# Stick-breaking attention on four keys a partition instead of two

## The chip, the cores and the metric

The kernel runs on all eight cores of one Trainium2 chip; each core computes one of the eight batch entries and exchanges nothing with the others. The time of a run is the device time of the slowest core, in microseconds (us). Engines are named as in the profile: PE is TensorE (matmuls; PEld its weight loads), ACT is ScalarE, DVE is VectorE, POOL is GpSimd, SP is the engine that only issues DMAs here.

## What is computed

Two layers on a stream x of 2048 frames by 1024 channels. Layer 0 is a gated multi-scale pooling mixer. Layer 1 is strictly causal stick-breaking attention (16 heads of 64 channels) against one shared key/value projection. Each layer ends with a gated embedding add. The change touches the attention alone:

```
logits = einsum('bhtd,bhsd->bhts', q, k) * d**-0.5
mask = s_idx < t_idx
log_keep = where(mask, log_sigmoid(-logits), 0.0)
later = cumsum(log_keep, reverse=True) - log_keep          # over the keys s
a = where(mask, exp(log_sigmoid(logits) + later), 0.0)
out = einsum('bhts,bhsd->bhtd', a, v)
```

With E = exp(logit), log_sigmoid(-logit) is -ln(1 + E). A product of factors (1 + E) over neighbouring keys, its one logarithm, a running sum of logarithms over partitions by a matmul with a triangle of ones, and one exponential of that sum give all the weights: with S the keep-probability of everything from the first key of a group on, the weight of a key is its running product minus the one before, times S.

## The kernel before

**Stages.** Layer 0 runs to about 318 us of the span, then the first projections, then the attention from about 350 to 1091 us, then the output projection of layer 1 and its gated add. Heads go in pairs: a pair is a chunk c of 128 channels (NC_ = 8 chunks), so each instruction of the attention holds both heads, 2 x 512 columns wide. The 512 queries of a tile (qt, four of them) are the columns, keys are the partitions.

**Steps.** A step n is one query tile against 256 keys, two keys a partition (par 0 and 1; key 2p + par on partition p). `SEQ` lists the 20 steps of a chunk, `NT` = 160 in all. Step (qt, sk) with j = sk - 2 qt: j = 1 is the later half of the diagonal, where only 256 of the 512 queries see a key (width 2 x 256, 4 steps a chunk); the other 16 of a chunk are 2 x 512 wide.

**The work of a step n.** PE: `pe_qk` (L630, one pair of matmuls for each par, the two heads on the two halves of the array; masks are added by L634) into the one logit buffer, PSUM banks 0 and 1. ACT: `act_e` exponentiates them (L872), par 0 into `E0`, par 1 into `E1`. DVE: `dve_u` makes 1 + E0 (L1108), `dve_p` makes (1 + E1)(1 + E0) in E1 (L1114). ACT: `act_sp` takes the logarithm (L883). PE: `pe_tri` sums it over partitions (L647) into banks 2 and 3. ACT: `act_g` exponentiates the sum (L898) into `gb`. DVE: `dve_as` makes the weights of par 1, (P - 1) * g (L1124), `dve_ae` those of par 0, E0 * g (L1130). PE: `pe_av` multiplies them with the values (L672); `pe_comp` completes the running sum for the next step (L655). At the end of a query tile `dve_y1` multiplies by the gate (L1137).

**What sets the order.** The order on each engine is written out by hand: one loop over n on each engine, in which the parts of steps n, n - 1 and n - 2 are interleaved; engines meet only at semaphores. Between them the projections of the next chunk are filled in: a chunk has 16 "takes" (k, q, v, z for each of four tiles of frames). A take is 8 matmuls of 512 columns (L581; a v take is 32 of 128, L577), for k and q one more for the norm, three passes of 512 columns on ACT (`act_pass1` to `act_pass3`) and one write on DVE (`dve_take`; for v two, L1072 and L1083, since values are stored as differences of neighbouring keys). In chunk 7 the first 16 output projections (`pe_out1`, `dve_out1`) stand in their place, from its seventh step on. SP loads the projection weights of the next chunk; POOL is idle in the attention but for issuing three weight loads.

## Time and profile before

| | us |
|---|---|
| median of three runs (lowest to highest) | 1195.1 (1193.87 to 1197.27) |
| profiled execution, span of the slowest core (core 4) | 1194.8 |
| spans of the other cores | 1185.9 to 1192.4 |
| busy in that span: PE, DVE, ACT, POOL | 1054.0, 939.5, 872.9, 179.5 |
| attention, from the first E to the last gated product | 350 to 1090.6 |

The profile is of one execution on one core. Busy time is the union of an engine's instructions; instructions on DVE and ACT overlap a little in the records, since the next one starts before the recorded end of the one before. PE's busy time contains the latency of its pipeline, so it is not PE at its peak. Idle time of an engine is put down to what released it.

### The profile page before, as it was taken

The numbers are of one execution on the slowest core, as the hardware profiler recorded it, in microseconds if no ns is written. First come the engines' busy times: TensorE is split into PE (matmuls) and PEld (weight loads), VectorE is DVE, ScalarE is ACT, GpSimd is POOL, SyncE is SP. The second block draws the span as 40 slices with busy tenths as digits, with TensorE's granted clock in tenths as the row PEclk, the third lists the DMA queues.
The fourth block names the chain that finished last, engine by engine and source line by source line (L and its number), as shares of the span: only waits on it lengthen the run. The fifth ranks groups of instructions, "written<-read, shape, count | busy, mean of one in ns | idle before, by whom it ended". The sixth has DMA issues, their size and how long they took to land.

```text
span 1194.8 us, 21855 instructions; the slowest of 8 cores (1185.9 to 1194.8 us)
## 1 busy us (share of the span) xinstructions
PE 1054.0 (88%) x5781; PEld 439.3 (37%) x5888; DVE 939.5 (79%) x1212; ACT 872.9 (73%) x1211; POOL 179.5 (15%) x224
## 2 busy tenths in 40 slices
PE   4879999998989988889889889889889887999997
PEld 1324434443444323333333333333333332333443
DVE  3666877433559999999999999999999999896332
ACT  2343322357659999999999999999999998895222
POOL 2004555376400000000000000000000000002335
PEclk9989999999989999999999999999999998899999
DMA  8996666741000010000000000000000006301223
GB/s 158 206 241 155 157 158 154 176 109 18 1 28 1 19 27 10 2 20 18 1 19 18 2 19 10 10 18 10 10 19 10 2 1 106 63 1 45 75 76 115
DMA packets 67334, 68.36 MB, mean 57 GB/s; under 512 B 38672, under 2 KB 55056, under 8 KB 66320
## 3 DMA queue, kind: packets, MB, share of 16 engines
q1 hardware_dynamic: 63040, 44.06, 14.1%
q0 software_dynamic: 3744, 22.55, 10.1%
q8 instruction: 54, 0.88, 0.3%
q14 instruction: 64, 0.52, 0.2%
q10 hardware_dynamic: 432, 0.35, 0.1%
HBM read 66.41 MB, written 16.78 MB: 70 GB/s over the span
## 4 chain that ended last, share of the span: by engine, by line
PE 56%; ACT 18%; issue 13%; DVE 7%; DMA 4%; POOL 1%; ACTq 1%; DVEq 0%; another core or an unknown queue 0%; SPq 0%; POOLq 0%
PE ps L552 8%; ACT E L872 8%; PE ps L506 8%; PE ps L581 7%; PE ps L630 6%; PE ps L647 5%; PE ps L672 5%; ACT spb L883 3%; PE ps L532 3%; PE ps L616 3%; PE ps L634 3%; DMA Win<-a_w_in 3%; ACT lnv L857 2%; PE ps L549 2%; PE ps L577 2%
## 5 line engine op out<-in xcount | busy, mean ns | idle before, releaser
L872 ACT ACTIVATE E<-ps 128x1024 f32<-128x1024 f32 (+1 forms) x320 | 307.2, 960 | 24.6 <-PE ps L634 19.3
L1114 DVE SCALAR_TENSOR_TENSOR E<-E,U 128x1024 f32<-128x1024 f32 (+1 forms) x160 | 178.6, 1116 | 17.4 <-ACT E L872 4.9
L883 ACT ACTIVATE spb<-E 128x1024 bf16<-128x1024 f32 (+1 forms) x160 | 159.9, 999 | 6.5 <-DVE E L1114 5.8
L630 PE MATMUL ps<-QT,KT 64*128 64x512 bf16 (+1 forms) x640 | 119.9, 366 | 47.7 <-ACT E L872 40.9
L506 PE MATMUL ps<-xh,Win 128*128 128x512 bf16 x502 | 121.7, 395 | 13.5 <-DVE xh L988 9.4
L672 PE MATMUL ps<-ab,Vt 128*64 128x512 bf16 (+1 forms) x704 | 124.3, 365 | 1.0 <-DVE ab L1130 0.7
L647 PE MATMUL ps<-spb,cstb 128*128 128x256 bf16 (+1 forms) x377 | 87.5, 326 | 29.8 <-ACT spb L883 20.3
L1108 DVE TENSOR_SCALAR U<-E 128x1024 f32<-128x1024 f32 (+1 forms) x160 | 101.3, 633 | 2.8 <-ACT E L872 2.8
L366 POOL DMA_DIRECT2D xh<-b_w_out x1 | 0.6, 570 | 676.0 <-PE ps L581 676.0
L389 POOL TENSOR_SCALAR wsb<-wst,vecs_sb 128x256 bf16<-128x256 f32 x128 | 79.8, 627 | 138.9 <-DMA wst<-w_kv 102.8
L1124 DVE SCALAR_TENSOR_TENSOR ab<-E,gb_y 128x1024 bf16<-128x1024 f32 x67 | 82.0, 1224 | 9.1 <-ACT gb_y L898 6.0
L630 PEld LDWEIGHTS ps<-QT,KT 64*128 64x128 bf16 x640 | 35.9, 93 | 138.0 <-issue 132.9
L577 PE MATMUL ps<-wsl_v,xh 128*128 128x128 bf16 x1024 | 83.6, 220 | 1.2 <-ACT lnv L851 1.2
L1124 DVE SCALAR_TENSOR_TENSOR ab<-E,gb 128x1024 bf16<-128x1024 f32 (+1 forms) x80 | 80.5, 1007 | 5.2 <-ACT gb L898 2.9
L506 PEld LDWEIGHTS ps<-xh,Win 128*128 128x128 bf16 x512 | 51.1, 100 | 82.7 <-issue 27.9
L1130 DVE TENSOR_TENSOR ab<-E,gb_y 128x1024 bf16<-128x1024 f32 x67 | 81.5, 1216 | 0.0
L1130 DVE TENSOR_TENSOR ab<-E,gb 128x1024 bf16<-128x1024 f32 (+1 forms) x80 | 80.2, 1002 | 0.0
L785 ACT ACTIVATE ubuf<-ps 128x512 f32<-128x512 f32 x32 | 19.1, 597 | 79.8 <-PE ps L506 63.2
L898 ACT ACTIVATE gb_y<-ps 128x1024 f32<-128x1024 f32 x67 | 69.9, 1043 | 7.5 <-PE ps L647 5.9
L577 PEld LDWEIGHTS ps<-wsl_v,xh 128*128 128x128 bf16 x1024 | 64.4, 98 | 26.9 <-issue 17.0
L655 PE MATMUL ps<-spb,cstb 128*128 128x512 bf16 (+1 forms) x249 | 68.6, 355 | 3.6 <-ACT gb_y L898 2.1
L581 PE MATMUL ps<-xh,wsl_k 128*128 128x512 bf16 x240 | 67.7, 386 | 4.3 <-DVE QT L1101 2.3
(102 smaller groups left out, 1741.2 us busy)
## 6 DMA issues: line engine op xcount, KB each, us to landing
wst<-w_kv SPq DMA_DIRECT2D x64, 128.0 KB, 3.7
wst<-b_w_in SPq DMA_DIRECT2D x64, 128.0 KB, 3.2
outT<-xT_sb SPq DMA_DIRECT2D x32, 256.0 KB, 2.5
xT_sb<-xT POOLq DMA_DIRECT2D x3, 2048.0 KB, 53.7
Win<-a_w_in POOLq DMA_DIRECT2D x8, 512.0 KB, 20.2
xT_sb<-xT SPq DMA_DIRECT2D x4, 512.0 KB, 9.9
Wout<-a_w_out POOLq DMA_DIRECT2D x1, 2048.0 KB, 47.4
Wgate<-ple_gate_w POOLq DMA_DIRECT2D x1, 2048.0 KB, 76.2
```

What stands on the lines that cost most here:

```text
L506: ins = e.matmul(ps[:, k % 4, :], Win[:, c, kc, z, :], xh[:, kc, :], start=(kc == 0), stop=(kc == NC_ - 1))
L577: ins = e.matmul(ps[:, b, bk * 128:(bk + 1) * 128], xh1[:, kc, v_keys(4 * tt + bk)], wsl['v'][:, kc, :], start=(kc == 0), stop=(kc == NC_ ...
L581: ins = e.matmul(ps[:, b, :], wsl[nm][:, kc, :], xh1[:, kc, tt * TT:(tt + 1) * TT], start=(kc == 0), stop=(kc == NC_ - 1))
L630: ins = e.matmul(ps[:, h, lo:TT], KT2[c % 2][p0:p0 + 64, sk * 256 + par:sk * 256 + 256:2], QT2[c % 2][p0:p0 + 64, qt * TT + lo:(qt + 1) * ...
L647: ins = e.matmul(ps[:, 2 + h, a:b], tri, spb[n % 2][:, h, a:b], start=(j == 1), stop=True, skip_group_check=True)
L672: ins = e.matmul(ps[p0:p0 + 64, 4, a:b], Vt2[c % 2][:, 2 * sk + par, p0:p0 + 64], ab[par][:, h, a:b], start=(j == 1 and par == 1), stop=(s ...
L872: e.activation(out=dst[:, :, lo:TT], in_=ps[:, 0:2, lo:TT], func=AF.Exp).then_inc(a_e, 1)
L883: e.activation(out=spb[n % 2][:, :, lo:TT], in_=E1[n % 2][:, :, lo:TT], func=AF.Ln).then_inc(a_sp, 1)
L1108: e.tensor_scalar(U0[:, :, lo:TT], E0[n % 3][:, :, lo:TT], 1.0, 1.0, ALU.add, ALU.mult).then_inc(v_u, 1)
L1114: e.scalar_tensor_tensor(E1[n % 2][:, :, lo:TT], E1[n % 2][:, :, lo:TT], 1.0, U0[:, :, lo:TT], ALU.add, ALU.mult).then_inc(v_p, 1)
L1124: e.scalar_tensor_tensor(ab[1][:, :, lo:TT], E1[n % 2][:, :, lo:TT], -1.0, gbuf(n)[:, :, lo:TT], ALU.add, ALU.mult).then_inc(v_as, 1)
L1130: e.tensor_tensor(ab[0][:, :, lo:TT], E0[n % 3][:, :, lo:TT], gbuf(n)[:, :, lo:TT], ALU.mult).then_inc(v_ae, 1)
```

## The change

A step is now one query tile against 512 keys, four keys a partition (k = 0 to 3, key 4p + k), so there are 10 steps a chunk and `NT` = 80. Off the diagonal (6 of 10 steps) a step is 2 x 512 columns wide; on the diagonal (4 of 10) the layout is 2 x 256 + 256 = 768 columns, since the first 256 queries see only the first 256 keys, and both heads of that corner share one 256-column block, on partitions 0 to 63 and 64 to 127.

For each step ACT makes four E (`act_e`, into slots of `Wa` or `Wb`); DVE makes 1 + E of slot 0 in place and then three products in place (`dve_u`, `dve_p`), so that the slots hold the running products; one logarithm of slot 3 (`act_sp`), one sum (`pe_tri`), one exponential (`act_g`); then all four weights by two DVE instructions on two slots each, (P - 1) * g (`dve_s`, 2 x 1024 or 2 x 768 elements a partition). The values are now running differences over four keys, written by a copy on ACT (`act_vc`, 384 columns), one subtraction on DVE and a copy on POOL (`pool_v3`); SP copies a part of them to the upper partitions for the diagonal (`sp_va`, 32 DMAs of 32 KB). `pe_carry` takes the place of `pe_comp`. To make room, the last 12 of the 32 tiles of x (3.1 MB) are written to DRAM after layer 0 (wait `d_xs` in `act_e` and `act_g`) and read back after the last weights (wait `d_xr` in `dve_out1`, from output tile 20 on). The fills go into numbered places, up to 7 in a step; a take is three places.

```diff
-SEQ = [(qt, sk) for qt in range(NTT) for sk in range(2 * qt + 1, -1, -1)]
+SEQ = [(qt, kb) for qt in range(NTT) for kb in range(qt, -1, -1)]
+WD, WF = 768, 1024
+def step_slots(n):
+    c, qt, kb, diag, w = step_info(n)
+    if not diag:
+        return (0, 1, 2, 3, 4, 5, 6)
+    return (0, 1, 2, 4, 5) if qt % 2 == 0 else (0, 1, 3, 5)
+O0 = (NC_ - 1) * NP + 14
 # SP
+        e.wait_ge(g_xadd, 32)
+        e.dma_start(out=xscr, in_=x_end).then_inc(d_xs, 16)
...
+        e.wait_ge(v_s1, NT)
+        e.wait_ge(v_s2, NT)
+        e.dma_start(out=x_end, in_=xscr).then_inc(d_xr, 16)
 # PE
         for n in range(NT + 2):
-            if n >= 2:
-                pe_comp(e, n - 2)
-            pe_fill(e, n, 0)
+            pe_place(e, n, 0)
             if n < NT:
                 pe_qk(e, n, 1)
-            pe_fill(e, n, 1)
-            t, _, _ = fill_step(n - 1)
-            if t in stat_at:
-                pe_stat(e, t)
             if 1 <= n <= NT:
                 pe_tri(e, n - 1)
+            pe_place(e, n, 1)
+            if n < NT:
+                pe_qk(e, n, 2)
             if n >= 2:
-                pe_av(e, n - 2, 1)
+                pe_av23(e, n - 2)
+            pe_place(e, n, 2)
+            if 1 <= n <= NT:
+                pe_carry(e, n - 1)
+            pe_place(e, n, 3)
+            if n < NT:
+                pe_qk(e, n, 3)
+            pe_place(e, n, 4)
+            pe_place(e, n, 5)
+            if 1 <= n <= NT:
+                pe_av01(e, n - 1)
             if n + 1 < NT:
                 pe_qk(e, n + 1, 0)
-            if n >= 2:
-                pe_av(e, n - 2, 0)
-            pe_fill(e, n, 2)
+            pe_place(e, n, 6)
 # ACT
+            act_place(e, n, 0)
             if n < NT:
                 act_e(e, n, 0)
+            act_place(e, n, 1)
             if 1 <= n <= NT:
                 act_sp(e, n - 1)
             if n < NT:
                 act_e(e, n, 1)
+            act_place(e, n, 2)
+            if 1 <= n <= NT:
+                act_g(e, n - 1)
+            if n < NT:
+                act_e(e, n, 2)
+            act_place(e, n, 3)
+            act_place(e, n, 4)
+            if n < NT:
+                act_e(e, n, 3)
+            act_place(e, n, 5)
+            act_place(e, n, 6)
 # DVE
-        for n in range(NT + 4):
+        for n in range(NT + 2):
             if 1 <= n <= NT:
-                dve_p(e, n - 1)
...
+                dve_p(e, n - 1, 3)
+            dve_place(e, n, 0)
             if n < NT:
                 dve_u(e, n)
+            dve_place(e, n, 1)
+            if n >= 2:
+                dve_s(e, n - 2, 2)
+            dve_place(e, n, 2)
+            if n < NT:
+                dve_p(e, n, 1)
+            dve_place(e, n, 3)
+            if n >= 2 and SEQ[(n - 2) % NS][1] == 0:
+                dve_y1(e, n - 2)
+            if 1 <= n <= NT:
+                dve_s(e, n - 1, 1)
+            dve_place(e, n, 4)
+            if n < NT:
+                dve_p(e, n, 2)
+            dve_place(e, n, 5)
+            dve_place(e, n, 6)
...
+    def dve_p(e, n, k):
+        w = step_info(n)[4]
+        W = Wk[n % 2]
+        e.wait_ge(a_e, 4 * n + k + 1)
...
+        e.scalar_tensor_tensor(W[:, k, 0:w], W[:, k, 0:w], 1.0, W[:, k - 1, 0:w],
+                               ALU.add, ALU.mult).then_inc(v_p, 1)
+    def dve_s(e, n, k):
...
+        e.scalar_tensor_tensor(ab[:, at:at + 2, 0:w], Wk[n % 2][:, at:at + 2, 0:w], -1.0,
+                               gb[n % 2][:, 0:w].unsqueeze(1).broadcast_to([128, 2, w]), ALU.add, ALU.mult).then_inc(v_s1 if k == 1 else v_s2, 1)
```

How this moves instructions is seen best in the last query tile of chunk 6. On DVE before, two neighbouring steps of 256 keys, with the write of a z take and the first half of that of a v take between them (E and U are the tiles of `dve_p` and `dve_u`, `ab` the weights):

```order
L1108 TENSOR_SCALAR U_83<-E_1_79 128x1024
L1114 SCALAR_TENSOR_TENSOR E_0_81<-E_0_81,U_83 128x1024
L1124 SCALAR_TENSOR_TENSOR ab_98<-E_1_82,gb_w 128x1024
L1095 TENSOR_TENSOR y_95<-ps,lnv_49 128x512
L1130 TENSOR_TENSOR ab_97<-E_0_78,gb_w 128x1024
L1108 TENSOR_SCALAR U_83<-E_2_80 128x1024
L1114 SCALAR_TENSOR_TENSOR E_1_82<-E_1_82,U_83 128x1024
L1124 SCALAR_TENSOR_TENSOR ab_98<-E_0_81,gb 128x1024
L1072 CAST Vt_94<-ps 128x2x128
L1130 TENSOR_TENSOR ab_97<-E_1_79,gb 128x1024
```

On DVE now, one step of 512 keys in the same tile, from its 1 + E to its last product (Wb belongs to this step, Wa to the one before):

```order
L1205 TENSOR_SCALAR Wb<-Wb 128x1024
L1227 SCALAR_TENSOR_TENSOR ab<-Wb,gb_99 128x2048
L1183 TENSOR_TENSOR Vt_90<-ps,vtmp 128x384
L1216 SCALAR_TENSOR_TENSOR Wb<-Wb 128x1024
L1227 SCALAR_TENSOR_TENSOR ab<-Wa,gb_98 128x2048
L1216 SCALAR_TENSOR_TENSOR Wb<-Wb 128x1024 x2
```

Eight instructions of two steps have become six, two of them of 2048 elements; the product of slot 3 now stands directly behind the one it reads (the x2), where before the product stood directly behind 1 + E.

On PE before, the same stretch, one step of 256 keys (L630 logits, L647 sum, L672 values, L655 completion, L577 a v take):

```order
L577 MATMUL ps<-wsl_v,xh_88 128x128 x5
L630 MATMUL ps<-QT_91,KT_89 128x512 x2
L577 MATMUL ps<-wsl_v,xh_88 128x128 x5
L647 MATMUL ps<-spb_100,cstb 128x512 x2
L672 MATMUL ps<-ab_98,Vt_93 64x512 x2
L630 MATMUL ps<-QT_91,KT_89 128x512 x2
L672 MATMUL ps<-ab_97,Vt_93 64x512 x2
L577 MATMUL ps<-wsl_v,xh_88 128x128 x6
L655 MATMUL ps<-spb_100,cstb 128x512 x2
```

On PE now, from the carry of the step before to the next step's sum (L668 logits, L704 sum, L721 carry, L746 values of slots 0 and 1, L615 a v take):

```order
L721 MATMUL ps<-spb_94,cstb 128x512 x2
L615 MATMUL ps<-wsl_v,xh_84 128x128 x5
L668 MATMUL ps<-QT_87,KT_85 128x512 x2
L615 MATMUL ps<-wsl_v,xh_84 128x128 x11
L746 MATMUL ps<-ab,Vt_89 64x512 x4
L668 MATMUL ps<-QT_87,KT_85 128x512 x2
L615 MATMUL ps<-wsl_v,xh_84 128x128 x11
L668 MATMUL ps<-QT_87,KT_85 128x512 x2
L704 MATMUL ps<-spb_93,cstb 128x512 x2
```

The sum and the carry come once for 512 keys, and the first logits of a step (the L668 directly behind L746) now stand behind the value products of two slots, which wait for a `dve_s` of 2048 elements; before, the logits of par 0 stood between the value products of par 1 and those of par 0.

## Rows read from the trace of the kernel before

**Rows 1.** Page, part 1: busy us, share of the span and instructions of each engine
```profile
PE 1054.0 (88%) x5781; PEld 439.3 (37%) x5888; DVE 939.5 (79%) x1212; ACT 872.9 (73%) x1211; POOL 179.5 (15%) x224
```

**Rows 2.** Windows: us from the start, length, busy time per engine, PEclk, DMA
```profile
400.00:947.00 547.00, 484.91 (x3010) 197.81 (x3061) 524.81 (x623) 523.95 (x699) 0.00 (x0) 1.00 0.05 13
996.20:1090.60 94.40, 83.25 (x402) 27.75 (x408) 89.02 (x105) 77.59 (x92) 1.44 (x3) 0.93 0.31 54
1004.00:1008.00 4.00, 2.75 (x20) 1.23 (x22) 3.31 (x5) 2.94 (x5) 0.00 (x0) 1.00 0.99 152
1012.00:1016.00 4.00, 3.33 (x13) 0.91 (x12) 3.69 (x5) 3.44 (x5) 0.00 (x0) 0.50 0.90 139
```

**Rows 3.** Waits of VectorE, 400 to 947 us: who waited, for whom, us, times, longest
```profile
DVE ab L1124 <- ACT gb_y L898: 4.7, 15, 0.4
```

**Rows 4.** Groups by line and shape, VectorE, whole span: busy us, mean ns, idle before
```profile
L1114 DVE SCALAR_TENSOR_TENSOR E<-E,U 128x1024 f32<-128x1024 f32 x128 | 156.5, 1222 | 11.1 <-ACT E L872 1.5 <-DVE U L1108 0.2
L1108 DVE TENSOR_SCALAR U<-E 128x1024 f32<-128x1024 f32 x128 | 87.9, 686 | 2.1 <-ACT E L872 2.1
...
L1114 DVE SCALAR_TENSOR_TENSOR E<-E,U 128x512 f32<-128x512 f32 x32 | 22.1, 692 | 6.3 <-ACT E L872 3.4
...
L1108 DVE TENSOR_SCALAR U<-E 128x512 f32<-128x512 f32 x32 | 13.5, 421 | 0.7 <-ACT E L872 0.7
L1083 DVE TENSOR_TENSOR Vt<-ps,Vt 128x256 bf16<-128x256 f32 x32 | 13.4, 419 | 0.4
L1072 DVE CAST Vt<-ps 128x256 bf16<-128x256 f32 x32 | 13.3, 417 | 0.0
```

**Rows 5.** Groups by line and shape, ScalarE, whole span
```profile
L872 ACT ACTIVATE E<-ps 128x1024 f32<-128x1024 f32 x256 | 266.9, 1043 | 19.2 <-PE ps L634 13.9 <-PE ps L630 4.4 <-issue 0.3
L883 ACT ACTIVATE spb<-E 128x1024 bf16<-128x1024 f32 x128 | 139.7, 1091 | 6.5 <-DVE E L1114 5.8
...
L872 ACT ACTIVATE E<-ps 128x512 f32<-128x512 f32 x64 | 40.2, 629 | 5.4 <-PE ps L634 5.4
```

**Rows 6.** Timeline of VectorE, attention of chunk 7: start, us, instruction, idle before
```profile
1000.60 0.69 DVE L1108 TENSOR_SCALAR U<-E 128x1024 f32<-128x1024 f32 x1
1001.39 1.23 DVE L1114 SCALAR_TENSOR_TENSOR E<-E,U 128x1024 f32<-128x1024 f32 x1
...
1068.22 1.21 DVE L1114 SCALAR_TENSOR_TENSOR E<-E,U 128x1024 f32<-128x1024 f32 x1
1069.35 1.22 DVE L1124 SCALAR_TENSOR_TENSOR ab<-E,gb_w 128x1024 bf16<-128x1024 f32 x1
```

**Rows 7.** Timeline of all engines at the end of attention
```profile
1082.04 1.21 DVE L1114 SCALAR_TENSOR_TENSOR E<-E,U 128x1024 f32<-128x1024 f32 x1
...
1083.40 1.06 ACT L883 ACTIVATE spb<-E 128x1024 bf16<-128x1024 f32 x1 [1.30 <-DVE E L1114]
...
1084.70 0.59 PE L647 MATMUL ps<-spb,cstb 128*128 128x512 bf16 x2 [0.80 <-ACT spb L883]
...
1085.50 1.03 ACT L898 ACTIVATE gb_w<-ps 128x1024 f32<-128x1024 f32 x1 [1.05 <-PE ps L647]
...
1086.77 1.23 DVE L1124 SCALAR_TENSOR_TENSOR ab<-E,gb_w 128x1024 bf16<-128x1024 f32 x1 [0.65 <-ACT gb_w L898]
...
1088.14 0.41 PE L672 MATMUL ps<-ab,Vt 128*64 128x512 bf16 x2 [0.23 <-DVE ab L1124]
```

**Rows 8.** Timeline of all engines at the start of attention
```profile
349.49 0.39 PE L634 MATMUL ps<-cstb 128*128 128x256 bf16 x2
...
349.98 0.60 ACT L872 ACTIVATE E<-ps 128x512 f32<-128x512 f32 x1 [1.71 <-PE ps L634]
350.68 0.43 DVE L1108 TENSOR_SCALAR U<-E 128x512 f32<-128x512 f32 x1 [0.70 <-ACT E L872]
```

**Rows 9.** Timeline of GpSimd: the last add of layer 0
```profile
316.48 1.52 POOL L398 TENSOR_TENSOR xT_sb<-xT_sb,ubuf 128x512 f32<-128x512 f32 x1 [0.85 <-DVE ubuf L1061]
```

**Rows 10.** Page, part 6: the output DMAs, KB each, us to landing
```profile
outT<-xT_sb SPq DMA_DIRECT2D x32, 256.0 KB, 2.5
```

More of the change, by code:

```diff
@@ L205, in build_program @@
     a1 = [at[0]]
[L206 to L208 removed]
+    Wa = sb("Wa", [128, 4, WF], F32, a1)
+    W0 = Wa[:, 0, :]
+    ab = sb("ab", [128, 4, WF], BF16, a1)
     at_wsl = a1[0]
@@ L363, in pool_program @@
                 pool_pload(e, 0, tt + 2)
+        for t in range(len(TAKES)):
+            if t in V_AT:
+                pool_v3(e, t)
         e.wait_ge(p_f, len(TAKES))
@@ new lines, in pe_tri, with pe_carry @@
+        ins.then_inc(p_cum, 1)
+    def pe_carry(e, n):
+        c, qt, kb, diag, w = step_info(n)
+        if kb == 0:
+            return
+        e.wait_ge(a_g, n + 1)
+        sp = spb[n % 2]
+        if diag:
+            for h in range(2):
+                bh = sp[:, 0:256] if h == 0 else sp[:, TT:WD]
+                e.matmul(ps[:, 2 + h, 256:TT], ones, bh, start=True, stop=True, skip_group_check=True)
+                e.matmul(ps[:, 2 + h, 0:256], (ones_h0, ones_h1)[h], sp[:, 256:TT], start=False, stop=True, skip_group_check=True)
+            return
+        for h in range(2):
+            e.matmul(ps[:, 2 + h, :], comp, sp[:, h * TT:(h + 1) * TT], start=False, stop=True, skip_group_check=True)
@@ new lines, in act_vc, with act_e @@
+    def act_vc(e, t):
+        i = V_AT[t]
+        e.wait_ge(p_f, t + 1)
+        if i >= 1:
+            e.wait_ge(g_v3, i)
+            e.wait_ge(v_f, max(s for s in V_AT if s < t) + 1)
+        e.activation(out=vtmp[:], in_=ps[:, take_bank(t), 128:TT].rearrange("p (k n) -> p k n", n=128), func=AF.Copy).then_inc(a_vc, 1)
+    def act_e(e, n, k):
+        w = step_info(n)[4]
+        e.wait_ge(p_qk, 4 * n + k + 1)
+        if n == 0 and k == 0:
+            e.wait_ge(v_xh, 2 * NC_ * NTT)
+        if n == 1 and k == 0:
+            e.wait_ge(d_xs, 16)
+        if n >= 2:
+            e.wait_ge(v_s1 if k <= 1 else v_s2, n - 1)
+        dst = Wk[n % 2][:, k, 0:w]
+        e.activation(out=dst, in_=psf[:, 0:w], func=AF.Exp).then_inc(a_e, 1)
```

468 lines of the change are left out of this document (243 added, 225 removed).

## The prediction

> **What bounds the kernel now.** I read the page's busy shares first, then the windows, then the waits, then the groups by shape and two timelines. Over the whole span PE is the busiest engine [rows 1], but that mixes three stages, and its busy time holds the latency of its pipeline. The change touches only the attention, so that stage decides. The window from 400 to 947 us is six chunks of it, 91.2 us each. There DVE is busy for 524.8 of 547.0 us (96%) and ACT for 523.9 (96%), PE for 484.9 (89%), at a granted clock of 1.00 [rows 2]. So two engines are nearly full at once: to relieve one of them alone buys at most what the other still waits for. DVE's idle time is 22.2 us in six chunks, 3.7 us in each; the longest named part of it is waiting for ACT's second exponential, 4.7 us in 15 waits [rows 3]. DVE is the engine to count, since the change takes work from ACT and PE but hardly from DVE.
>
> **How long a DVE instruction occupies the engine.** The product of 1024 elements is recorded with 1222 ns, that of 512 with 692 ns [rows 4]: 1.035 ns an element and a rest. But its follower starts 1.13 us after it [rows 6], so what it takes from the engine is its record less 0.085 us; I use that for every instruction. One that reads what its direct predecessor wrote starts later: 0.79 us after a 1 + E of 0.69 us [rows 6], where 0.60 would do, so 0.19 us more.
>
> **The DVE sum.** By that slope 768 elements are recorded with 957 ns, 1536 with 1752 and 2048 with 2282; 1 + E goes from 686 (1024) and 421 (512) to 553 ns for 768 [rows 4]. I take the slope to hold for 2048, since it is what 512 and 1024 give; the broadcast read of gb is not in this trace. Its price is bounded below at nothing (the products read two inputs at the same rate) and above, if it halved the rate, at twice the time, to which I come below.
>
> Before, a wide step of 256 keys takes 0.60 + 3 x 1.137 = 4.01 us of DVE, a narrow one 0.336 + 3 x 0.607 = 2.16; a chunk 16 x 4.01 + 4 x 2.16 = 72.8. After, a wide step of 512 keys takes 0.60 + 3 x 1.137 + 2 x 2.197 = 8.41, a diagonal one 0.468 + 3 x 0.872 + 2 x 1.667 = 6.42; a chunk 6 x 8.41 + 4 x 6.42 = 76.1. That is 3.3 us **more**: half of the 1 + E go, the cheapest instructions, but each partition of four keys has three products where two pairs had two. The values give 0.8 back: four times two writes of 0.42 us (L1083 [rows 4], and L1072 by its size) become four of 384 elements, 0.55. The other writes (12 takes, 4 gate products) stay at 10.1. So a chunk goes from 85.6 to 88.1 us of occupied DVE, +2.5.
>
> Before, 91.2 less 85.6 leaves 5.6 us a chunk for dependent starts and waits. After, only the product of slot 3 stands directly behind its source, in about 6 of 10 steps (a take lies between in the rest): 1.1 us. So a chunk lasts 88.1 + 1.1 + w = 89.2 + w, where w is what DVE still waits in a chunk. The change gains if w is below 2.0, and loses if it is above. **This w decides the case.**
>
> **The waits of the new order.** ACT's load falls: 20 logarithms and 20 sums' exponentials become 10 and 10. At 1043 ns for 1024 columns and 629 for 512 [rows 5] the E cost the same as before (8 chunks x 36,864 columns in both), and half of the logarithms (1091 ns each [rows 5]) and of the exponentials of the sum goes, about 19 us a chunk, less 4 copies of 384 columns (about 0.5 each). ACT is then some three quarters busy and is no bound by its sum. PE sheds half of its sums and completions and gains small diagonal matmuls; it is no bound either. What remains are two loops through three engines, with lengths from the trace:
>
> (a) From the last product to the weights: at the end of the attention, with nothing in between, the product ends at 1083.25, the logarithm starts at 1083.40, its sum at 1084.70, the exponential at 1085.50 and the weights at 1086.77 [rows 7]: 3.52 us. In the new order DVE has 1 + E, the weights of slots 2 and 3 of the step before and one product to do meanwhile: 3.85 us among wide steps, but 3.45 to 2.92 next to diagonal ones. By the order of a chunk the shortfalls are 0.6 once, 0.2 twice and 0.07 twice, 1.1 us.
>
> (b) From the weights of slots 0 and 1 to the next step's 1 + E: PE starts 0.14 us after DVE [rows 7], four value matmuls go in two overlapping pairs (a pair 0.41 [rows 7], of which 0.21 keeps the next one back), the logits follow with 0.39 (with masks 0.72), ACT starts 0.10 after PE and DVE 0.10 after ACT [rows 8]: 2.20 us for a wide next step, 2.33 for a diagonal one. DVE has two products meanwhile: 2.38 us in a wide step, no wait, but 1.85 in a diagonal one. So after each of the four diagonal steps it waits 0.35 to 0.48 us, 1.5 a chunk.
>
> To these come the takes: two passes on ACT directly behind each other last 1.2 us and delay the first E of a step in about a quarter of the six cases, 0.6 to 0.7 us each, about 1.1; and a write in place 6 can come before its pass has ended, about 0.7. Against them the writes of takes on DVE (0.6 us each) lie in the waits of (a) and (b) about half the time, -1.3. Sum: w = 1.1 + 1.5 + 1.1 + 0.7 - 1.3 = 3.1; I take **3.0**, and 1.2 to 5 as its bounds: the low end where the takes cover nearly all of (a) and (b), the high end where they cover nothing and each cross-engine start costs 0.05 us more. A chunk is then 92.2 us, +1.0; seven chunks +7.0.
>
> **Chunk 7.** It has output projections in place of takes; 996.2 to 1090.6 us before, 89.0 of 94.4 busy [rows 2]. DVE's sum grows by 3.3, less 0.6 for one output fewer (15, not 16, stand inside). There PE had little to do until the fills began, and its clock fell: PE busy for 2.75 of 4 us at 1.00, then 0.50 eight us later [rows 2], that is 1.2 GHz. The new order has no fills for the first 14 places, two and a half steps or some 20 us, about as long as before, so I expect the same fall and the same wait of DVE for it. Together +2.5.
>
> **Edges, costed at nothing or nearly.** The first step needs four E of 768 columns, each behind its logits, before anything else can go on; before, smaller ones. DVE idles some 6 to 7 us in both. The 3.1 MB that go to DRAM start after the last add of layer 0, at 318.0 [rows 9], and are waited for by the first E of step 1, some 38 us later. An output DMA of 256 KB lands in 2.5 us [rows 10]; twelve of them one after the other would be 30 us, and at the 152 GB/s of the window from 1004 us [rows 2] it is 21. Both fit. The way back starts with the last weights and is needed about 28 us later; it fits too, and if not, it costs 2 us. POOL and SP carry 32 small copies each, with several steps of time; they cost nothing unless they are over 5 us late. Edges: 0, with +1 and -1 as bounds.
>
> **Sum:** 1194.8 (the profiled span, which stands 0.3 below the median) + 7.0 + 2.5 = 1204.3 us; as a formula, 1180.3 + 8 w.
>
> **The rivals.**
>
> *The waits vanish (faster).* For it: ACT and PE both get about a fifth of a chunk free, and DVE's only sizeable waits were on ACT [rows 3]. With w = 1 the formula gives 1188.3. Against it: (b) runs through PE and is not shortened by an idle ACT. It needs w under 1.36 to be faster by more than 0.3%. Chance 0.20.
>
> *Fixed costs weigh more (faster).* 24 DVE instructions a chunk go. If each cost its full recorded rest, 692 - 512 x 1.035 = 162 ns, and not 162 - 85 = 77 as the starts show, they would give 24 x 0.085 = 2.0 us a chunk more, 16 in all: 1188. The starts in [rows 6] speak against it. Chance 0.05. The Trainium skill, "VectorE: DVE Perf Modes", section "The TRN2 errata", has it so: a two-input fp32 instruction lasts (N + 151) / 0.96 ns, and many small tiles pay the fixed part each time; by it the sum is that 1188. The trace agrees with the duration (1222 against 1224 ns), but not with each follower paying all of it.
>
> *Nothing measurable.* w between 1.36 and 2.26: 1191 to 1198. Chance 0.20.
>
> *PE's clock falls inside the chunks (slower).* Where v takes are the fills, a wide step gives PE some 4.8 us of work in 9.7, by the matmul times above. In chunk 7 it fell from 1.00 to 0.50 after a stretch with 2.75 of 4 us recorded busy [rows 2]. Should it fall once in each of the seven other chunks, with 3 us of DVE waiting each, it is 1204 + 21 = 1225. It decides from one fall in every other chunk on. Chance 0.08. The Trainium skill, "TensorE: Matmul & The Clock Gate", section "HAM oscillation", warns of this: an engine that waits in every round can be throttled in every round. The trace agrees for chunk 7 only.
>
> *The doubled weights are not what they say.* If the zero-step read of gb halved the rate, 20 instructions a chunk would each cost 2 us more, over 300 us in all. Chance 0.02.
>
> **How the numbers follow.** The forecast's own case, w from 2.26 to 5, 1198 to 1220, has 0.45. Faster by over 0.3% (3.6 us, about what a measurement of this kernel can tell from no change): 0.20 + 0.05 = 0.25. Within: 0.20. Slower: 0.45 + 0.08 + 0.02 = 0.55. The range reaches from w = 1.2 (1190) to 1219; it leaves out about a tenth on each side.
>
> **What would show it.** In the changed trace: `dve_s` at 2.28 us for 2048 elements and its follower 2.20 after it; ACT busy share in the attention near 75%, DVE 95 to 97%; a chunk of 92 us; DVE idle before 1 + E of the steps after diagonal ones, released by ACT's E, and before the weights of slots 0 and 1, released by `gb`; PE's clock at 1.00 outside chunk 7. Wrong it is if DVE waits less than 2 us a chunk, if the long instruction departs from the slope, or if the clock or the DRAM trips show up as waits.

## The result, and the profile after

The changed kernel takes **1316.2 us** (median of three runs, 1311.3 the shortest) beside 1195.8 for the kernel before: ratio 1.0996, interval 1.097 to 1.1023. It is slower by 120 us, where 9.5 were forecast. A fourth run took 1378.9 us at a lower clock on four of its cores; such slow runs of any kernel stand outside all medians, ratios and times here.

First the page of after, from parts 1 and 2:

```profile
PE 1081.9 (82%) x6032; PEld 462.9 (35%) x6032; DVE 961.7 (73%) x1020; ACT 775.3 (59%) x1083; POOL 197.5 (15%) x256
...
PEclk9989999999899889999998989898998996898999
```

ACT is busy for 98 us less than in [rows 1], DVE for 22 us more, and the span grew by 120. Some 20 us are thus work of DVE, as forecast; the rest is time in which DVE waits. Where it lies, the start of each chunk's first 1 + E tells. Six chunks from the second to the seventh last 104.7 to 108.2 us (91.3 to 91.5 before), the first 106.3 (97.0), and chunk 7 with its tail 113.9 (94.3). Together that is 98 + 20 = 118 of the 120 us.

The windows of after, on the slowest core (columns as in [rows 2]):

```profile
400.00:1060.00 660.00, 521.90 (x3300) 225.09 (x3300) 559.81 (x497) 472.22 (x627) 17.99 (x24) 0.94 0.05 12
...
1095.00:1105.00 10.00, 8.87 (x34) 2.26 (x34) 8.37 (x7) 5.41 (x8) 0.28 (x1) 0.51 0.92 150
1105.00:1115.00 10.00, 6.84 (x30) 2.14 (x29) 7.07 (x7) 4.68 (x6) 1.05 (x2) 0.50 0.98 168
1115.00:1125.00 10.00, 7.85 (x35) 2.42 (x33) 7.35 (x7) 5.64 (x6) 0.00 (x0) 0.50 0.90 185
1125.00:1135.00 10.00, 9.76 (x50) 3.70 (x51) 7.08 (x7) 4.70 (x6) 0.00 (x0) 0.78 0.00 0
```

DVE is busy for 85% of the first window where it was busy for 96% [rows 2]. In a chunk of 106.2 us that is 90.1 busy and 16.1 idle; before, 87.5 busy and 3.7 idle. So DVE's work grew by 2.6 us a chunk, and its waits by 12.4. PE is idle too (79% busy, before 89%), and ACT (72%). **Three engines wait for each other**, and PE's granted clock, 1.00 before, is 0.94. The other lines are the start of chunk 7, to which I come back.

The DVE groups by shape in that window:

```profile
L1227 DVE SCALAR_TENSOR_TENSOR ab<-Wb,gb 128x2048 bf16<-128x2048 f32 x37 | 85.1, 2299 | 11.5 <-ACT gb L999 11.5
...
L1205 DVE TENSOR_SCALAR Wa<-Wa 128x768 f32<-128x768 f32 x13 | 7.3, 560 | 18.3 <-ACT Wa L981 18.3
L1205 DVE TENSOR_SCALAR Wb<-Wb 128x768 f32<-128x768 f32 x12 | 6.7, 560 | 8.5 <-ACT Wb L981 8.5
```

The slope of [rows 4] holds for 2048 elements (2282 ns forecast, 2299 measured, and 2286 on the other half of the steps), also with gb read twice over, and the follower starts 2.20 us later, as forecast. L1205 is 1 + E, and 768 elements mark a diagonal step. What DVE, PE and ACT wait for in the same window (us in total, times, longest):

```profile
DVE ab L1227 <- ACT gb L999: 29.6, 26, 2.1
DVE Wa L1205 <- ACT Wa L981: 26.1, 18, 2.1
DVE Wb L1205 <- ACT Wb L981: 17.4, 17, 2.4
DVE KT L1200 <- ACT lnv L937: 7.4, 6, 1.7
DVE y L1235 <- PE ps L754: 5.0, 6, 1.1
...
```
```profile
PE ps L704 <- ACT spb L988: 40.1, 26, 1.9
PE ps L746 <- DVE ab L1227: 21.0, 32, 1.2
PE ps L673 <- ACT Wa L981: 20.6, 23, 1.7
...
```
```profile
ACT Wa L981 <- PE ps L668: 27.9, 32, 2.0
...
```

In the kernel before, between 400 and 947 us, PE's largest waits are these:

```profile
PE ps L630 <- ACT E L872: 30.7, 67, 0.8
...
```

No wait of PE for another engine is longer than 0.8 us there. Now the longest are of 1 to 2 us, and those for the logarithm (L704) last 1.5 us in the mean. The first three lines of DVE are the loops (a) and (b) of the prediction: (a), before the weights, 4.8 us in a chunk (29.6 over 6.2 chunks; 1.1 forecast), (b), before 1 + E, 7.0 (43.5 over 6.2 chunks; 1.5 and 1.1 for the takes forecast). The writes of takes wait for 2.0 (0.7), and the gate products (L1235), which had no term, for 1.0.

The waits of (b) don't lie only where they were forecast. The prediction put 1.5 us of them before the four steps that follow a diagonal one. In the mean of chunks 1 to 6 these four have 3.2 us, and 3.9 lie elsewhere: 1.3 before the first step of a chunk, 1.7 before the diagonal step of the last query tile and 0.8 before (2, 0). The 25 diagonal steps alone have 26.8 of the 43.5 us (18.3 and 8.5 in the lines above).

How (b) comes about, the timeline shows for the weights of the last step of a chunk, with the diagonal steps (0, 0) and (1, 1) of the next one behind it (start, length, in brackets the idle time before and its releaser):

```profile
673.54 2.29 DVE L1227 SCALAR_TENSOR_TENSOR ab<-Wb,gb 128x2048 bf16<-128x2048 f32 x1 [0.76 <-ACT gb L999]
...
675.75 0.69 DVE L1193 TENSOR_TENSOR y<-ps,lnv 128x512 bf16<-128x512 f32 x1
676.35 2.01 DVE L1216 SCALAR_TENSOR_TENSOR Wa<-Wa 128x768 f32<-128x768 f32 x2
...
676.58 0.38 PE L632 MATMUL ps<-sqk,cstb 128*128 128x512 bf16 x1 [1.17 <-DVE y L1193]
...
677.17 0.62 PE L746 MATMUL ps<-ab,Vt 128*64 128x512 bf16 x4
...
677.72 0.30 PE L673 MATMUL ps<-QT,KT 64*128 64x256 bf16 x2
...
678.86 0.81 ACT L981 ACTIVATE Wb<-ps 128x768 f32<-128x768 f32 x1 [0.43 <-PE ps L680]
...
680.13 0.56 DVE L1205 TENSOR_SCALAR Wb<-Wb 128x768 f32<-128x768 f32 x1 [1.77 <-ACT Wb L981]
```

The weights are done at 675.8, but PE doesn't multiply them with the values until 677.17: in its queue the norm matmul of a take (L632) stands ahead, with five matmuls of a v take behind it, and the norm matmul waits for the write of the take before (L1193), which stands behind the weights on DVE. Then the four value products, the logits, the masks and the E follow, and DVE, through with its two products at 678.36, waits 1.77 us. The bare path from the start of the logits to the E is 1.14 us for a diagonal step (677.72 to 678.86), where the prediction had 0.82.

Over chunks 1 to 6 the mean from the end of such weights to the E whose logits stand behind them on PE is 3.39 us if that E is of a diagonal step and 1.85 if of a wide one, where the prediction had 1.38 and 1.06. The shortest are 3.03 and 1.26: the path to a diagonal step was taken too short by over 1.6 us every time.

In two of the four diagonal steps of a chunk it is not PE that is late but ACT. In the stretch below the masks of the next step end at 732.45, and its E starts 1.76 us later, behind the second and third pass of a take, of which the second had waited 1.18 us for its norm matmul (L632), behind these logits in PE's queue:

```profile
732.07 0.38 PE L680 MATMUL ps<-cstb 128*128 128x512 bf16 x1
...
732.98 0.60 ACT L931 ACTIVATE lnv<-ps 128x512 f32<-128x512 f32 x1 [1.18 <-PE ps L632]
...
734.21 0.79 ACT L981 ACTIVATE Wa<-ps 128x768 f32<-128x768 f32 x1
...
735.10 0.56 DVE L1205 TENSOR_SCALAR Wa<-Wa 128x768 f32<-128x768 f32 x1 [1.67 <-ACT Wa L981]
```

From the last product to the weights (a) it is 6.0 us in diagonal and 5.6 in wide steps, against 3.52 for the bare chain [rows 7] and at most 3.85 of other work that DVE was expected to have meanwhile.

In a stretch in which PE waits for the logarithm, its clock is seen to fall:

```profile
658.89 1.01 PE L704 MATMUL ps<-spb,cstb 128*128 128x512 bf16 x2 [1.49 <-ACT spb L988]
```
```profile
654.00:658.00 4.00, 2.35 (x24) 1.16 (x21) 4.00 (x6) 2.93 (x5) 0.57 (x1) 1.00 0.14 20
658.00:662.00 4.00, 3.10 (x10) 0.73 (x10) 4.00 (x5) 3.11 (x4) 0.19 (x1) 0.57 0.12 45
```

After a stretch with 2.35 of 4 us recorded busy, the granted clock is 0.57, and the sum of two matmuls takes 1.01 us, not 0.59 as in [rows 7].

### The profile page after: what moved, and what is told of

The parts are those of the page before. It is cut to its first block, busy times and chain, and to the rows that moved or that the text cites. A ratio compares the mean times of both kernels' runs of the same rounds, so it can differ in the third digit from the quotient of the medians.

```text
span 1315.3 us, 21233 instructions; the slowest of 8 cores (1304.5 to 1315.3 us)
## 1 busy us (share of the span) xinstructions
PE 1081.9 (82%) x6032; PEld 462.9 (35%) x6032; DVE 961.7 (73%) x1020; ACT 775.3 (59%) x1083; POOL 197.5 (15%) x256
## 4 chain that ended last, share of the span: by engine, by line
PE 53%; DVE 17%; issue 13%; ACT 12%; DMA 3%; DVEq 1%; POOL 1%; ACTq 1%; SPq 0%; POOLq 0%
DVE ab L1227 9%; PE ps L619 9%; PE ps L590 8%; PE ps L544 7%; PE ps L570 3%; PE ps L657 3%; PE ps L746 3%; PE ps L668 3%; DMA Win<-a_w_in 3%; ACT Wb L981 3%; ACT Wa L981 2%; ACT spb L988 2%; PE ps L587 2%; PE ps L751 2%; PE ps L753 2%
## 5 line engine op out<-in xcount | busy, mean ns | idle before, releaser
L981 ACT ACTIVATE Wa<-ps 128x1024 f32<-128x1024 f32 (+1 forms) x160 | 149.7, 936 | 82.9 <-PE ps L668 40.4
L981 ACT ACTIVATE Wb<-ps 128x1024 f32<-128x1024 f32 (+1 forms) x160 | 149.8, 936 | 79.4 <-PE ps L680 42.4
L1227 DVE SCALAR_TENSOR_TENSOR ab<-Wa,gb 128x2048 bf16<-128x2048 f32 (+1 forms) x80 | 165.7, 2072 | 19.8 <-ACT gb L999 19.6
L1227 DVE SCALAR_TENSOR_TENSOR ab<-Wb,gb 128x2048 bf16<-128x2048 f32 (+1 forms) x80 | 166.3, 2079 | 15.7 <-ACT gb L999 15.7
L1216 DVE SCALAR_TENSOR_TENSOR Wa<-Wa 128x1024 f32<-128x1024 f32 (+1 forms) x120 | 133.6, 1114 | 8.1 <-ACT Wa L981 5.5
L1216 DVE SCALAR_TENSOR_TENSOR Wb<-Wb 128x1024 f32<-128x1024 f32 (+1 forms) x120 | 133.6, 1113 | 7.7 <-ACT Wb L981 4.9
L411 POOL CAST Vt<-vtmp 128x128 bf16<-128x128 f32 x32 | 21.5, 673 | 743.5 <-ACT vtmp L967 743.5
L668 PE MATMUL ps<-QT,KT 64*128 64x512 bf16 x384 | 82.9, 423 | 29.5 <-ACT Wa L981 15.0
L422 POOL TENSOR_SCALAR wsb<-wst,vecs_sb 128x256 bf16<-128x256 f32 x128 | 76.2, 598 | 135.9 <-DMA wst<-w_kv 99.6
L746 PE MATMUL ps<-ab,Vt 128*64 128x512 bf16 x384 | 65.7, 421 | 31.5 <-DVE ab L1227 31.2
L615 PE MATMUL ps<-wsl_v,xh 128*128 128x128 bf16 x1024 | 83.3, 224 | 0.2 <-issue 0.2
L615 PEld LDWEIGHTS ps<-wsl_v,xh 128*128 128x128 bf16 x1024 | 70.2, 115 | 28.4 <-issue 15.9
L999 ACT ACTIVATE gb<-ps 128x1024 f32<-128x1024 f32 (+1 forms) x80 | 74.8, 935 | 4.5 <-DVE ab L1227 1.8
L704 PE MATMUL ps<-spb,cstb 128*128 128x512 bf16 x96 | 30.6, 402 | 52.2 <-ACT spb L988 51.6
L619 PE MATMUL ps<-xh,wsl_z 128*128 128x512 bf16 x256 | 73.1, 404 | 0.0
L619 PE MATMUL ps<-xh,wsl_q 128*128 128x512 bf16 x256 | 71.6, 393 | 0.0
## 6 DMA issues: line engine op xcount, KB each, us to landing
xscr<-xT_sb SPq DMA_DIRECT2D x1, 3072.0 KB, 10.6
xT_sb<-xscr SPq DMA_DIRECT2D x1, 3072.0 KB, 12.4
```

The lines of the kernel that those rows point to most:

```text
L422: e.tensor_scalar(wsb[r % RD][:], wst[r % RD][:], vecs[:, g:g + 1], 1.0, ALU.mult, ALU.mult).then_inc(g_w, 1)
L615: ins = e.matmul(ps[:, b, bk * 128:(bk + 1) * 128], xh1[:, kc, tt * TT + bk:(tt + 1) * TT:4], wsl['v'][:, kc, :], start=(kc == 0), stop=(k ...
L619: ins = e.matmul(ps[:, b, :], wsl[nm][:, kc, :], xh1[:, kc, tt * TT:(tt + 1) * TT], start=(kc == 0), stop=(kc == NC_ - 1))
L668: ins = e.matmul(ps[:, bank + h, :], KT[p0:p0 + 64, k0 + k:k0 + TT:4], QT[p0:p0 + 64, q0:q0 + TT], start=start, stop=True, skip_group_chec ...
L746: ins = e.matmul(ps[p0:p0 + 64, 4, :], V[:, 4 * kb + k, p0:p0 + 64], ab[:, k, h * TT:(h + 1) * TT], start=False, stop=end, skip_group_chec ...
L981: e.activation(out=dst, in_=psf[:, 0:w], func=AF.Exp).then_inc(a_e, 1)
```

## Experiments

**The theory** (in-order loops): DVE's sum is as forecast, and what costs the time is what stands ahead of the critical instruction in PE's and ACT's queues: value products and norm matmuls ahead of the next logits, the sum (waiting for the logarithm) ahead of a fill and of the third and fourth logits, passes of takes ahead of an E. The loops share instructions, so they lengthen each other. **Rivals**: DVE's work itself sets the pace (then removing DVE work returns all of it); PE's clock is the cause and not the effect (then holding it up returns the time); the takes are too much for the new places.

**1. Only the order.** Three edits that move instructions and remove none, alone and together.

```diff
# PE: logits ahead of the value products
-            if 1 <= n <= NT:
-                pe_av01(e, n - 1)
             if n + 1 < NT:
                 pe_qk(e, n + 1, 0)
+            if 1 <= n <= NT:
+                pe_av01(e, n - 1)
```

> The changed kernel with one move: on PE the first logits of step n+1 stand ahead of the value products of slots 0 and 1 of step n-1, not behind them. Theory L (loops through PE's and ACT's in-order queues set the pace; DVE waits 43 us for the first E in 660 us of the changed trace): these waits shrink to a few us, the run loses 20 to 50 us of its 1316, and DVE's idle time before 1 + E goes. Theory K (PE's clock, granted 0.95 on average, makes everything late): under 8 us. Theory D (DVE's own occupancy is the bound): nothing.

```diff
# PE: the fill ahead of the sum
+            pe_place(e, n, 1)
             if 1 <= n <= NT:
                 pe_tri(e, n - 1)
-            pe_place(e, n, 1)
```

> The changed kernel with one move: on PE the fill of place 1 stands ahead of the running sum, which waits for ScalarE's logarithm, not behind it. PE's trace shows 40 us of waiting there in 660 us. Theory L: PE spends the fill (0.4 to 0.7 us) in that wait and the third logits of the step come that much earlier; 10 to 35 us less than 1316. Theory K: under 8 us, and the clock rises a little since PE waits less in one piece. Theory D: nothing.

```diff
# ACT: a pass behind the first E
-            act_place(e, n, 0)
             if n < NT:
                 act_e(e, n, 0)
+            act_place(e, n, 0)
```

> The changed kernel with one move: ScalarE's passes of place 0 stand behind the first E of the step, not ahead of it. Theory L: a pass there waits for PE's fill of place 6, which comes after the logits that the E needs; 5 to 20 us less. Theory K: under 5 us.

All three together:

> The changed kernel with three moves at once: first logits of the next step ahead of the value products (alone: 24 us less), the fill of place 1 ahead of the sum (alone: 8 to 10 less, with the clock down from 0.95 to 0.94), and ScalarE's passes of place 0 behind the first E instead of ahead. Theory L: they add up and more, since each loop left is the next to bind: 45 to 75 us less than 1316. Theory K: they add up to 30 at most, since less waiting in PE's way also makes no more work for it.

| | us | ratio to before, interval | us against the change |
|---|---|---|---|
| the change | 1316.2 | 1.0996 (1.097 to 1.1023) | |
| logits first | 1291.2 | 1.0802 (1.0776 to 1.0828) | -25 |
| fill before the sum | 1308.2 | 1.0937 (1.0882 to 1.0992) | -8 |
| pass behind E | 1309.7 | 1.0961 (1.0939 to 1.0982) | -7 |
| all three | 1266.4 | 1.0585 (1.0559 to 1.0612) | -50 |

The intervals of the second and the third move overlap that of the change, so neither is clear by itself; the first and all three together are. The three alone add up to 40 us, together they give 50; the difference of 10 is no larger than what these intervals leave open. That the loops hand the wait to each other is better seen in the waits of DVE, between 400 and 1060 us of "logits first", of "fill before the sum" and of "pass behind E":

```profile
DVE ab L1227 <- ACT gb L999: 28.7, 27, 1.6
DVE Wa L1205 <- ACT Wa L981: 22.8, 12, 2.5
DVE Wb L1205 <- ACT Wb L981: 9.0, 10, 1.5
```
```profile
DVE Wa L1205 <- ACT Wa L981: 28.0, 18, 2.2
DVE Wb L1205 <- ACT Wb L981: 27.8, 18, 2.8
DVE ab L1227 <- ACT gb L999: 11.3, 25, 0.8
```

```profile
DVE KT L1200 <- ACT lnv L937: 14.8, 12, 1.7
DVE Wb L1205 <- ACT Wb L981: 12.5, 17, 1.8
DVE QT L1200 <- ACT lnv L937: 9.8, 12, 0.9
...
DVE Wa L1205 <- ACT Wa L981: 9.0, 9, 1.4
...
```

With the logits first, the waits before 1 + E fall from 43.5 to 31.8 us, where the expectation had a few us, and those before the weights stay. With the fill first (the sum then finds its logarithm) the waits before the weights fall from 29.6 to 11.3, and those before 1 + E rise to 55.8: PE comes later to the logits, and its clock in the chunks is also lower (0.91 for 0.94), so the two can't be told apart there. With the pass behind the first E, the waits before 1 + E halve, from 43.5 to 21.5 us, and those of the two diagonal steps that ACT had held (1.3 and 1.7 us above) fall to 0.12 and 0.15. Yet a chunk still lasts 106.0 us, for 106.2: the writes of the takes now wait for 25.3 us, for 12.7 before the move, and the gate products for 12.7, for 6.0. This is the handing over at its plainest.

**2. Is it DVE?** Only slots 0 and 2 get weights, and PE takes these for 1 and 3 as well: two weights of four are left out, half of each long DVE instruction. That is some 19 us of DVE a chunk, about 150 in all (6 x 2 x 1.06 + 4 x 2 x 0.80 us a chunk). Once in the change, once with the three moves and the zeros of experiment 3.

```diff
-        e.scalar_tensor_tensor(ab[:, at:at + 2, 0:w], Wk[n % 2][:, at:at + 2, 0:w], -1.0,
-                               gb[n % 2][:, 0:w].unsqueeze(1).broadcast_to([128, 2, w]), ALU.add, ALU.mult)
+        e.scalar_tensor_tensor(ab[:, at, 0:w], Wk[n % 2][:, at, 0:w], -1.0,
+                               gb[n % 2][:, 0:w], ALU.add, ALU.mult)
```

> The changed kernel in which only slots 0 and 2 get weights (half of each weights instruction of VectorE; PE multiplies slot 0's and slot 2's twice), so half of the weights are left out. VectorE's occupancy falls by 19 us a chunk. Theory D: a chunk falls by all of it, 106 to 87 us, total 150 less. Theory L: the loop from one last product over logarithm, sum, two E and their logits to the next holds no weights and is 9 us or more in a wide step, so a chunk falls by less, 8 to 13 us, total 60 to 110 less. Theory K: in between.

> The three moves and the matmuls by zeros (1257 us), with weights for slots 0 and 2 only (half of each weights instruction; half of the weights left out): VectorE's occupancy is 19 us a chunk less. In the changed order this gave 56 of 150 us. If the moves have made VectorE the bound, it gives 100 us or more here; if the loops without weights in them are next, 40 to 90: 1167 to 1217.

Measured 1260.1 us (1.0542, 1.052 to 1.0564) and 1223.3 (1.0246, 1.023 to 1.0263): 56 and 34 us of the 150 come back. That is less than any of the expectations had, the theory's own included (60 and 40 at the least). The window of the first, and its longest waits (the lines are shifted by 1):

```profile
400.00:1040.00 640.00, 530.07 (x3412) 231.16 (x3410) 464.27 (x515) 486.56 (x649) 14.51 (x26) 0.95 0.05 12
```
```profile
DVE ab L1228 <- ACT gb L1000: 38.8, 29, 2.1
...
DVE Wb L1206 <- ACT Wb L982: 24.8, 26, 1.8
DVE Wb L1217 <- ACT Wb L982: 24.6, 27, 2.1
```

DVE, now 73% busy, waits at the same places, and for E inside a step too (L1217). With a fifth of its work gone, no engine is full, and the kernel is still slower than the one before. So DVE's work alone does not set the pace of the change; it is one link of the loops.

**3. Is it the clock?** Four matmuls of 512 columns by a block of zeros go into the sum's bank ahead of the wait for the logarithm, so that PE works where it would wait; the values don't change.

```diff
# in pe_tri
+        if n >= 1:
+            e.wait_ge(a_g, n)
+            for i in range(4):
+                e.matmul(ps[:, 2, :], zeros, cstb[:, 0:TT], start=False, stop=True, skip_group_check=True)
         e.wait_ge(a_sp, n + 1)
```

> The changed kernel with four matmuls of 512 columns by a block of zeros added to the sum bank, ahead of PE's wait for the logarithm, in each step; the result stays the same. They take 0.86 us of PE, where it waits 1.5 us in the trace. The run with thinned takes (clock 0.82, 26 us slower than the change) says that PE's clock is a large part. Theory K: the clock rises from 0.95 to 0.98 or more and 15 to 50 us go. Theory L alone: the added work delays PE where the wait is short, 0 to 15 us more.

> The three moves and the matmuls by zeros together. Both theories: the least time of all so far. If the clock is 0.99 or more and VectorE's waits are still over 5 us a chunk, what is left is theory L; I expect 1215 to 1245 us.

In the change, the cores' clock rises from about 0.951 to 0.970 (0.94 to 0.97 between 400 and 1040 us), and the time is 1311.2 us (1.0974, 1.0952 to 1.0997): 5 us less, where the two intervals overlap, and a chunk lasts 106.0 us, for 106.2. With the three moves the clock is 0.985, as before the change, and the time 1257.2 (1.0519, 1.0502 to 1.0535), 9 us less than the moves alone, but more than the 1215 to 1245 expected. The zeros are work on PE themselves, so 5 and 9 us are what they return net, and in the change's own order the clock was not held up fully. The moves raise the clock too (to 0.98 between 400 and 1040 us), but they do not work through it: at nearly the same clock, the moves take 1266.4 us and the zeros alone 1311.2. So of the 120 us the clock is a small part. The window of the kernel with moves and zeros (the mended kernel from here on), and its waits of DVE between 400 and 1040 us:

```profile
400.00:1040.00 640.00, 571.61 (x3709) 249.69 (x3708) 587.48 (x522) 492.67 (x658) 18.92 (x26) 1.00 0.05 12
```
```profile
DVE ab L1232 <- ACT gb L1004: 13.8, 20, 1.3
DVE KT L1205 <- PE ps L681: 5.6, 6, 0.9
DVE QT L1205 <- PE ps L681: 5.5, 6, 1.0
...
DVE QT L1205 <- ACT lnv L942: 5.3, 7, 0.8
DVE KT L1205 <- ACT lnv L942: 5.1, 6, 1.1
```

(The lines are shifted by 5: L1205 is the write of a take here, L1210 is 1 + E.) A chunk is 98.2 us, 90.1 busy on DVE and 8.1 idle. Beside the kernel before, that is 2.6 more busy and 4.4 more idle.

**4. Is it the takes?** First PE alone: the projections of chunks 2 to 7 do only 3 of their 8 matmuls (v: 2 of 8), the rest is left out.

```diff
-            for kc in ((0, 1), (2, 3, 4), (5, 6, 7))[part]:
+            for kc in ((0,), (4,), (7,))[part] if c >= 2 else ((0, 1), (2, 3, 4), (5, 6, 7))[part]:
```

> The changed kernel in which the projections of chunks 2 to 7 leave out five of eight input channels' matmuls (values: six of eight), so they are computed from part of the stream; ScalarE and VectorE do all they did. It takes about 13 us of PE work out of each of six chunks. Theory L: PE's fills lie in the loops, so a chunk falls from 106 us by 4 to 9 us; total 25 to 55 us less. Theory K: PE is idler, its clock falls more, and the time stays or rises. Theory D: nothing.

Measured 1342.7 us (mean of two runs; 1.1234, 1.1207 to 1.1261): with less to do on PE the kernel is **slower** than the change, by 26 us, where the theory of the loops had 25 to 55 less. The rival on the clock had the direction right. The window and two groups of PE (logits L670, values L748):

```profile
400.00:1040.00 640.00, 494.66 (x2253) 162.09 (x2253) 525.98 (x465) 440.07 (x584) 18.81 (x23) 0.70 0.05 12
```
```profile
L670 PE MATMUL ps<-QT,KT 64*128 64x512 bf16 x278 | 74.5, 528 | 30.5 <-ACT Wa L983 17.6 <-ACT Wb L983 12.8
L748 PE MATMUL ps<-ab,Vt 128*64 128x512 bf16 x280 | 63.0, 541 | 14.8 <-DVE ab L1229 14.5
```

The granted clock is 0.70 where it was 0.94. With 947 matmuls fewer in the same 640 us PE is busy for 495 us where it was for 506, and what lies in the loops lasts longer: a matmul of the logits 0.53 us for 0.42, one of the values 0.54 for 0.41. So the clock is a small part of the change's loss, but a large one once PE has less to do. Cut down on all engines (PE with 3 of 8 matmuls and an eighth of the columns, ACT and DVE at an eighth of the columns but for the write of z) and with the zeros in it:

> The changed kernel in its own order, with the takes of chunks 2 to 7 cut to an eighth on every engine (64 of 512 columns, 32 of 128 for values; the z write of VectorE stays whole), so the projections of these chunks are mostly left out; with the matmuls by zeros, to hold the clock. VectorE's occupancy falls by 5 us a chunk, to 83. Theory L1 (the prediction's own reckoning: without takes the two loops through the engines cost 2.6 us a chunk): chunks of 86 to 88 us, 1316 becomes 1190 to 1205. Theory L2 (a third loop, last product, logarithm, sum, third E, fourth E, last product, and the single logit buffer bind by themselves, takes or not): chunks of 93 us or more, 1230 to 1270.

1293.4 us (1.0834, 1.0815 to 1.0854), outside what either theory expected, with a clock of 0.79 in the window: the zeros held it only in part. This says nothing clean about the takes. So the next two keep PE's work whole, and cut only ACT's passes, DVE's writes of k, q and v and POOL's copy in chunks 2 to 7 (to an eighth of the columns, for v a quarter), once in the change and once with moves and zeros:

```diff
+        tn = 64 if c >= 2 else TT
-            e.activation(out=sqk[:], in_=ps[:, take_bank(t), :], func=AF.Square)
+            e.activation(out=sqk[:, 0:tn], in_=ps[:, take_bank(t), 0:tn], func=AF.Square)
...
```

> The changed kernel in its own order; in chunks 2 to 7 ScalarE's passes of the takes and VectorE's writes of k, q and v are cut to an eighth of their columns (most of these projections is left out), PE does all of its work, so its clock has what it had. VectorE's occupancy falls 5 us a chunk, ScalarE's 17. Theory L1 (fills' passes in ScalarE's in-order queue delay the E and the logarithm, and with them VectorE): w falls from 17 us a chunk to under 7, chunks of 84 to 91 us, total 1190 to 1235. Theory L2 (the chain of logits and E with one logit buffer, the value products in PE's way, and the sum bind without takes too): chunks of 96 to 101 us, only the 5 us of VectorE's occupancy and a few more: total 1250 to 1285.

> The same thinning with the three moves and the matmuls by zeros (1257 us with whole takes, chunks of 98.2 us, of which VectorE waits 8). L1: chunks of 84 to 88 us, total 1175 to 1190. L2: chunks of 90 to 94 us, total 1205 to 1230.

The first takes 1268.0 and 1269.7 us in two runs; its chunks last 98.3 to 99.6 us, with a clock of 0.95 between 400 and 1040 us; the second takes 1230.8 us (1.0304, 1.0281 to 1.0326), with chunks of 94.2 to 95.9. A chunk falls by 7 and by 4 us, about as the theory had it where the chain binds without takes too. With nearly all of ACT's and DVE's part of the takes gone, the change still takes 99 us a chunk where the kernel before takes 91 with all its takes. DVE is busy for 4.9 and 4.6 us less in a chunk (550.8 and 580.0 of 640 us): in the change's order the takes cost a chunk 2 us beyond their work on DVE, in the mended order nothing. They sit in the loops but are not the cause.

**5. The masks.** The mended kernel without its masks (two matmuls of 256 and 512 columns behind each diagonal logits; the output then counts later keys):

> The three moves and the matmuls by zeros (1257 us), without the causal masks on the diagonal steps, which are left out (two matmuls less for each logit group, 0.32 us of 0.72). If diagonal steps are bound by the chain logits, E, logits of the single buffer, each is 1.0 to 1.3 us shorter: chunks of 98.2 fall to 93.5 to 95, total 1225 to 1235. If they are bound by VectorE or by its waits for the exponential of the sum: under 8 us.

1250.2 us (1.0478, 1.0453 to 1.0504), 7 us less, though the clock fell to about 0.965. The shortest path from the start of a diagonal step's logits to its E went from 1.14 to 0.71 us; 0.43 us less in front of each of 16 E would be 6.9 us a chunk if all of it were on the path. In chunks 1 to 6 nothing of it shows: they last 98.4 us in the mean, for 98.3. But since the clock of the window fell from 1.00 to 0.96, a gain and a loss may have cancelled, and the run does not clear this path.

No version came near the 1195 us of the kernel before. The best that computes the same is the one with the three moves and the zeros, 1257.

## Why the prediction was wrong

- **The sign** was right and had the larger chance (0.55); **the size** was wrong by a factor of about 13, and 1316 lies far outside 1190 to 1219. That DVE's work grows and that its waits decide was right reasoning; the waits themselves were mis-sized.
- **Right**: the time of the 2048-element instruction and of its follower; the DVE sum (+2.5 a chunk forecast, +2.6 measured); the trip to DRAM and back (10.6 and 12.4 us to landing, nobody waits for either); that the gain or loss hangs on w. Right by luck: ACT's share of about three quarters. It is 72%, but of a longer chunk, 76.0 us of records, where three quarters of 92.2 are 69. Right in part: that (b) goes through PE and that ACT doesn't shorten it; in two of ten steps (b) goes through ACT's passes. The rivals "the waits vanish", "fixed costs weigh more" and "nothing measurable" are out, and so is "halved rate".
- **The step that failed is w.** It was taken as 3.0 us a chunk with bounds of 1.2 and 5. Measured, a chunk is 106.2 = 89.2 + 17.0. By its terms, in us a chunk: (a) 4.8 for 1.1, (b) with the takes in it 7.0 for 2.6, the writes of takes 2.0 for 0.7, the gate products 1.0 for nothing, an E inside a step 0.6 for nothing, and the -1.3 for takes that would lie in the waits does not show. Together 15.4 for 3.1; the remaining 1.7 of the 14.0 stand in no named wait. Three things in it were wrong.
  1. *The engines' sums.* ACT "is no bound by its sum" and PE "is no bound either" took these engines out of the argument. They don't bind by their sums but by the order of their queues. I walked through each loop as though it had PE and ACT to itself, with only two passes of takes ahead of its own instructions. Experiment 1 shows it: the same instructions in another order return 50 us.
  2. *The loops were added up one by one*, each with the full cover of DVE's other work. But when one loop is late, what it shares with the next is late too; the pass behind the first E takes 22 us of waiting from 1 + E, and 19 of them come back before other instructions of DVE. There is also a third loop that I did not price: the last product of step n - 1, logarithm, sum, fill, logits, third E, logits, fourth E, last product of step n. The single logit buffer lets no logits start before the E ahead is done. That this third loop binds is read from the order of the queues; no run changes it alone. That half of DVE's weights' work can go and only 56 of 150 us return (experiment 2) bounds what DVE's own sum can explain.
  3. *The small terms.* The value products of a diagonal step are eight matmuls of 256 columns in pieces, 0.91 us on PE by the timeline below, where (b) had two pairs that keep their followers back by 0.21 each; the logits of a diagonal step with their masks take 1.14 us to the E, where it had 0.82; and the norm matmul of a take in place 5, which stands ahead of them and waits for DVE, was not in (b) at all. The pieces can be read in the changed code beside [rows 7]; the norm matmul only in the order of PE.

```profile
650.64 0.30 PE L751 MATMUL ps<-ab,Vt 128*64 128x256 bf16 x2
...
651.55 0.47 PE L615 MATMUL ps<-wsl_v,xh 128*128 128x128 bf16 x5
```

- **The clock.** The rival said that it would fall inside the chunks, with a chance of 0.08 and 21 us. It does fall there (0.94 for 1.00), so that chance was too small; held up by zeros it returns 5 and 9 us. For chunk 7 "the same fall" was forecast: before, the clock means 0.76 and 0.56 in the two tens of us from 1004; after, it is 0.50 to 0.51 in three tens of us from 1095, as the windows above show, with PE recorded busy for 8.87, 6.84 and 7.85 us of them. Why it stays down longer was not tested. Chunk 7 grew by 19.6 us, where 2.5 had been forecast. The Trainium skill, "TensorE: Matmul & The Clock Gate", section "HAM oscillation", warns that an engine which waits in every round can be throttled in every round. The trace agrees in part: each 100 us between 400 and 1000 us has a mean of 0.91 to 0.98, so the clock falls in every chunk, but not in every step.

**What stays open.** The moves and the zeros bring a chunk from 106.2 to 98.2 us, so order and clock account for 8 of the 15 us that a chunk grew by; 2.6 are DVE's own work. The other 4.4 are waits of DVE that are left, and no run says what they are. 3.3 of its 8.1 idle us are writes of takes that wait for passes or for PE (L1205), 2.1 the waits before the weights. How much of it is the single logit buffer was not tried, since no PSUM bank is free for a second one. That the order of PE's queue and ACT's is the place is shown by the moves; whether it was the norm matmul, the fill or the value products in a single step is read from the timeline and not shown by a run of its own.
